# Gathering the experts' input rows in 64 and 464 slots instead of two halves of 264

### What does this kernel compute?

```python
hid = silu(x_e @ w_gate[e]) * (x_e @ w_up[e])   # 2048 -> 512, for the rows of expert e
out[rows of e] += weight * (hid @ w_down[e])    # 512 -> 2048
```

### What was edited?

The 528 slots are split into 64 and 464 instead of 264 and 264. The one-hot matrix is built in the same two parts. The first part is gathered ahead of expert 0. Of the 16 blocks of the second part, four are gathered ahead of expert 0's turn, two between its turn and its down products, and ten behind its down products, with the spreading of the slot table behind them; VectorE's and ScalarE's share of the work moves with them. In the order of loads, pairs 8 and 9 now go into slots 0 to 3 (read last by expert 0's down products), and pairs 10 and 11 into slots 4 to 7, which wait for the end of the gather. Some buffers in `r_c` change places.

```diff
-HX = NSLOT // 2
+GATHERED = (slice(0, WIN), slice(WIN, NSLOT))
...
-    out = FIRST_PAIRS + FIRST_PAIRS + ROW_SLOTS[0:4:2]
+    out = FIRST_PAIRS + FIRST_PAIRS + FIRST_PAIRS[0:2] + ROW_SLOTS[0:4:2]
     while len(out) < N_PAIR:
         out.append(out[len(out) - 6])
...
-            elif g < 8:
+            elif g < 10:
                 sp.wait_ge(main["used"], used_pair(g - 4))
-            elif g < 10:
+            elif g < 12:
                 sp.wait_ge(gath_full, 2 * KD)
             else:
                 sp.wait_ge(main["used"], used_pair(g - 6))
...
-        def gather(half):
-
-            cols = slice(half * HX, (half + 1) * HX)
+        def gather(half, first, n):
+
+            cols = GATHERED[half]
+            w = cols.stop - cols.start
             if half == 0:
-                pe.wait_ge(hot_ready, 3)
+                pe.wait_ge(hot_ready, 1)
                 pe.wait_ge(rows_lo, KD)
                 pe.wait_ge(rb_ready, 2)
-            else:
+            elif first == 0:
                 pe.wait_ge(rs_taken, 1)
+                pe.wait_ge(hot_ready, 2)
...
-            for k in range(KD):
+            for k in range(first, first + n):
...
-                out = ps[:, 4 + k % 4, 0:HX]
+                out = ps[:, 4 + k % 4, 0:w]
...
             mm.then_inc(sems["turned"], 1)
+            gap(1)
             if sems is main and e == 0:
-                spread_slots()
-            gap(1)
+                pe.wait_ge(pq_taken, 1)
             pe.wait_ge(sems["hid"], e + 1)
...
-        gather(0)
+        gather(0, 0, KD)
...
-                elif e == 0 and j == 3:
-                    gather(1)
...
             def gap(part):
                 if e:
                     units(e - 1, 4 + 2 * part, 2, main)
+                elif part == 0:
+                    gather(1, 0, 4)
+                else:
+                    gather(1, 4, 2)
...
         for e in range(E):
             main_expert(e)
+            if e == 0:
+                gather(1, 6, KD - 6)
+                spread_slots()
...
-        take_gather(0)
+        take_gather(0, 0, KD)
+        spread_hot(1)
...
-        take_gather(1)
+        take_gather(1, 0, 2)
...
+            else:
+                take_gather(1, 2, 2)
             take_hidden(e, main)
             if e:
                 add_unit(6, e - 1, main)
                 add_unit(7, e - 1, main)
-            build_sel(e, scol[:, e:e + 1], main)
+                build_sel(e, scol[:, e:e + 1], main)
+            else:
+                take_gather(1, 4, 2)
             dve.wait_ge(main["used"], PARTS * e + 8)
             take_y(e, main)
+            if e == 0:
+                take_gather(1, 6, KD - 6)
+                build_sel(e, scol[:, e:e + 1], main)
```

More of the change, by code:

```diff
@@ L189, in build @@
     pT = place("pT", [P, 2, TOK], F32, r_c + 20992)
-    rs_bc = place("rs_bc", [P, NSLOT], F32, r_c + 4096)
-    iota = place("iota", [P, NSLOT], F32, r_c + 6464)
-    onehot = place("onehot", [P, 3, NSLOT], F32R, r_c + 8832)
+    rs_bc = place("rs_bc", [P, NSLOT], F32, r_c + 7872)
+    iota = place("iota", [P, NSLOT], F32, r_c + 9984)
+    onehot = place("onehot", [P, 3, NSLOT], F32R, r_c + 1536)
     over = place("over", [P, E, 4], F32, r_c + 18432)
@@ L199, in build @@
     xwin = place("xwin", [P, 2, KD, WIN], F32, r_c)
-    ysb = place("ysb", [P, 2, 512], F32, r_c + 8192)
-    posb = place("posb", [P, 4, TOK], F32, r_c + 12288)
+    ysb = place("ysb", [P, 2, 512], F32, r_c + 12416)
+    posb = place("posb", [P, 4, TOK], F32, r_c + 8192)
     sgl = place("sgl", [P, F], F32, r_c + 16512)
@@ L937, in _ @@
             dense(n, 0, pT, 2)
-        def gather(half):
-            cols = slice(half * HX, (half + 1) * HX)
+        def gather(half, first, n):
+            cols = GATHERED[half]
+            w = cols.stop - cols.start
             if half == 0:
-                pe.wait_ge(hot_ready, 3)
+                pe.wait_ge(hot_ready, 1)
                 pe.wait_ge(rows_lo, KD)
                 pe.wait_ge(rb_ready, 2)
-            else:
+            elif first == 0:
                 pe.wait_ge(rs_taken, 1)
[L948 to L951, removed]
-            for k in range(KD):
+                pe.wait_ge(hot_ready, 2)
+            if first == 0:
+                for c in range(3):
+                    r = ROWS[c]
+                    mm = pe.matmul(ps[:, 3, 0:w], rb[0:r, c, :], onehot[0:r, c, cols].bitcast(F32), start=(c == 0), stop=(c == 2))
+                mm.then_inc(rs_full, 1)
+            for k in range(first, first + n):
                 i = half * KD + k
@@ L987, in turn_slots @@
         def turn_slots():
+            pe.wait_ge(rs_taken, 2)
             for c in range(3):
@@ L995, in spread_slots @@
         def spread_slots():
-            pe.wait_ge(pq_taken, 1)
             pe.wait_ge(gath_taken, 2 * KD)
@@ L1294, in take_slots, with take_spread @@
             act.activation(pqrow[0:4, :], ps[0:4, 3, 0:TOK], ACT.Copy).then_inc(pq_taken, 1)
+        def take_spread():
             for q in range(4):
@@ L1306, in _ @@
             take_y(e, main)
+            if e == 0:
+                take_spread()
         act.wait_ge(table_out, 16)
@@ L1648, in _, with spread_hot @@
         dve.wait_ge(hot_zero, 1)
[L1649 to L1656, removed]
+        def spread_hot(part):
+            cols = GATHERED[part]
+            for c in range(3):
+                r = ROWS[c]
+                last = dve.tensor_scalar(onehot[0:r, c, cols], iota[0:r, cols], pos[0:r, 0, c:c + 1], None, ALU.is_equal)
+            link(last)
+            for c in range(3):
+                r = ROWS[c]
+                last = stt(onehot[0:r, c, cols], iota[0:r, cols], pos[0:r, 1, c:c + 1], onehot[0:r, c, cols].bitcast(F32),
+                           ALU.is_equal, ALU.add)
+            link(last)
+            dve.tensor_copy(onehot[32:32 + NB, 2, cols], onehot[0:NB, 2, cols].bitcast(F32)).then_inc(hot_ready, 1)
+        spread_hot(0)
         dve.wait_ge(softmax_out, 1)
@@ L1670, in build_sel, with take_gather @@
             dve.tensor_tensor(sel[:, :], sel[:, :], seltmp[:, :], ALU.add).then_inc(sems["sel_ready"], 1)
[L1672 to L1677, removed]
+        def take_gather(half, first, n):
+            cols = GATHERED[half]
+            w = cols.stop - cols.start
+            if first == 0:
+                dve.wait_ge(rs_full, half + 1)
+                dve.tensor_copy(rs_bc[:, cols], ps[:, 3, 0:w]).then_inc(rs_taken, 1)
+                dve.wait_ge(rs_taken, half + 1)
+            for k in range(first, first + n):
                 dve.wait_ge(gath_full, half * KD + k + 1)
-                stt(xTs[:, k, cols], ps[:, 4 + k % 4, 0:HX], g2[:, k:k + 1], rs_bc[:, cols], ALU.mult, ALU.mult)\
+                stt(xTs[:, k, cols], ps[:, 4 + k % 4, 0:w], g2[:, k:k + 1], rs_bc[:, cols], ALU.mult, ALU.mult)\
                     .then_inc(gath_taken, 1)
-        take_gather(0)
+        take_gather(0, 0, KD)
+        spread_hot(1)
         link(dve.tensor_copy(offs[0:1, 0:E], off[0:1, :]))
```

### What did one profiled run look like?

One profiled execution on the slowest core, in us unless ns is written; L12 is line 12 of the kernel. 1 busy time (PEld: TensorE's weight loads), 2 busy tenths in 40 slices (PEclk: granted clock), 3 DMA queues, 4 the chain that ended last, 5 costly groups with the idle time before them and its releaser, 6 DMA issues. The chain is left out here.

```text
span 1496.0 us, 17840 instructions
## 1 busy us (share of the span) xinstructions
PE 1427.9 (95%) x7469; PEld 827.5 (55%) x7469; DVE 637.2 (43%) x1248; ACT 227.0 (15%) x383; POOL 127.2 (9%) x113
## 2 busy tenths in 40 slices
PE   9999999999999999999999999999999999997996
PEld 7888887899863343343334333433343334334996
DVE  5698854754552232223223322322232223226775
ACT  3000046733310000000000000000000000004342
POOL 1000002242000000000000000000000000000241
PEclk8999999999999999999999999999999999999998
DMA  9945340365479999999999999999999999996461
GB/s 270 309 155 202 122 113 1 97 172 175 191 302 412 424 428 427 429 427 427 427 428 428 427 428 429 427 426 427 428 428 428 427 428 428 427 424 189 133 173 63
DMA packets 122202, 482.63 MB, mean 323 GB/s; under 512 B 5241, under 2 KB 87713, under 8 KB 96610
## 3 DMA queue, kind: packets, MB, share of 16 engines
q1 hardware_dynamic: 120778, 475.45, 80.0%
q0 software_dynamic: 912, 2.89, 0.7%
q10 hardware_dynamic: 432, 3.15, 0.5%
HBM read 479.06 MB, written 3.42 MB: 323 GB/s over the span
## 5 line engine op out<-in xcount | busy, mean ns | idle before, releaser
L1012 PE MATMUL ps<-ring,xwin 128*64 128x512 f32 x1984 | 452.5, 597 | 25.5 <-DMA ring<-in_w_up_dram 25.5
L1738 DVE TENSOR_TENSOR hT<-hT,ps 128x528 f32<-128x528 f32 x256 | 171.6, 702 | 354.2 <-PE ps L976 350.8
L1012 PEld LDWEIGHTS ps<-ring,xwin 128*64 128x64 f32 x1984 | 140.6, 136 | 286.9 <-issue 286.9
L1034 PE MATMUL ps<-ring,hid 128*64 128x512 f32 x1024 | 236.6, 616 | 0.0
L700 PE MATMUL ps<-xT,ring 128*128 128x264 f32 x1024 | 232.4, 389 | 0.0
L700 PEld LDWEIGHTS ps<-xT,ring 128*128 128x128 f32 x1024 | 196.0, 192 | 33.8
L976 PE MATMUL ps<-sel,ysb 64*128 64x264 f32 x1024 | 184.8, 415 | 1.5 <-DVE ysb L1730 0.8
L976 PEld LDWEIGHTS ps<-sel,ysb 64*128 64x128 f32 x1024 | 103.5, 186 | 111.1 <-issue 100.6
L1034 PEld LDWEIGHTS ps<-ring,hid 128*64 128x64 f32 x1024 | 72.7, 141 | 146.9 <-issue 136.0
L647 POOL COPY xwin<-xTs 128x1024 f32 x31 | 32.4, 1046 | 837.9 <-PE ps L1012 819.4
L1287 ACT ACTIVATE sgl<-ps 64x512 f32<-64x512 f32 x32 | 18.8, 588 | 526.2 <-PE ps L1012 526.2
(11 more groups left out here) (341 smaller groups left out, 1272.5 us busy)
## 6 DMA issues: line engine op xcount, KB each, us to landing
ring<-in_w_gate_dram SPq DMA_DIRECT2D x64, 2048.0 KB, 16.0
ring<-in_w_up_dram SPq DMA_DIRECT2D x64, 2048.0 KB, 20.5
ring<-in_w_down_dram SPq DMA_DIRECT2D x64, 2048.0 KB, 18.2
ring<-in_w_in_dram SPq DMA_DIRECT2D x32, 512.0 KB, 8.7
ring<-in_w_in_dram SPq DMA_DIRECT2D x16, 1024.0 KB, 8.0
ring<-in_w_out_dram SPq DMA_DIRECT2D x16, 1024.0 KB, 5.8
ring<-in_w_pg_dram SPq DMA_DIRECT2D x16, 1024.0 KB, 5.9
ring<-in_w_ple_dram SPq DMA_DIRECT2D x2, 1024.0 KB, 4.8
```

The source lines that it names most:

```text
L1012: mm = pe.matmul(ps[part * WIN:(part + 1) * WIN, 0, :], window(k), weights(2 * j + part)[:, kk * F:(kk + 1) * F], start=(k == 0), stop=(k ...
L1034: mm = pe.matmul(ps[half * WIN:(half + 1) * WIN, 2 + b, :], hid[:, t, :], weights(8 + t)[:, q * 512:(q + 1) * 512], start=(t == 0), stop=( ...
L1738: dve.tensor_tensor(pair, pair, ps[:, b:b + 2, 0:TOK], ALU.add).then_inc(sems["added"], 1)
```

### How fast was the old version?

| | |
|---|---|
| median of 3 runs | 1497.32 us (1496.03 to 1501.69) |
| profiled execution's own time | 1497.86 us |
| its span | 1496.0 us |
| TensorE busy | 1427.9 us (95%) |
| VectorE busy | 637.2 us (43%) |
| ScalarE, GpSimd busy | 227.0 us, 127.2 us |
| DMA over the span | 482.63 MB, mean 323 GB/s |

### What was expected?

From expert 1 on the loads were taken to bound the kernel, the end moving with expert 1's start. The terms 7.9 - 2.6 + 1.0 - 0.7 made about 5.5 us later: 1502.5 us, range 1496 to 1508.

### Faster or slower?

The kernel now needs 0.86% more time.

The change makes the kernel slower: 1511.87 us median of 5 runs (1509.89 to 1516.69) against 1498.75 us for the kernel before (5 runs, two more than above; 1496.03 to 1501.69), a ratio of 1.0086 with a 95% interval of 1.0069 to 1.0104. The profiled execution has a span of 1509.7 us, 13.7 more than before.

A forecast was written before the change was run, and what follows sets the result against it.

The forecast's parts named there:

- The side: Whole kernel: about 5.5 us later; chances 0.06 faster by over 0.5%, 0.69 within, 0.25 slower by over 0.5%.
- What sets the end: Load stream from expert 1 on: its last standstill, waiting for expert 1's first products, sets the end, which moves with them.
- The new gap: Load stream: loads 10 and 11 wait for the gather's end; the same delay, not one on top.
- The floor of a matmul: First gather's 64-column matmuls: fixed part and weight load hold each near 0.10 us.
- 464 columns cost 7.9 us more: Second gather: from 11.64 us at 264 slots to an estimated 19.5 at 464 columns, 7.9 more.
- The first gather shrinks to about 9 us, 2.6 less: Gather ahead of expert 0, 64 columns: about 9 us, 2.6 less; in proportion about 3 us, 8.6 less.
- Expert 0 starts earlier, and its products have no term in the sum: Expert 0 and its w_down loads start earlier, but don't set the end; no size given.
- The exposed end of the gather, 1.0 us: Behind the gather's last matmul: VectorE's scaling exposed, 0.60 us a block for 264 columns, an estimated 1.0 for 464.
- the idle around expert 0's gating, 0.7 us gained: Around expert 0's gating: about 0.7 us of idle goes.
- The way to the other side: 64-column matmuls cost only their columns, TensorE at most level, fuller load stream takes up the stall at 460: 1495 us.

### Why was the prediction wrong?

The main cause of the loss is the split: the first part's 64-column matmuls bring TensorE's granted clock from 1.00 down to 0.50 and are hardly cheaper than the 264-column ones they replace (0.111 us instead of 0.122 at the full clock), while the second part costs all of its 464 columns (0.207 us a matmul). With the split alone put back to 264 and 264 the kernel took 1499.55 us, 1.0007 of the time before (0.9989 to 1.0025).

The prediction was 1502.5 us, within 1496 to 1508, and most likely no change of over 0.5%. The time is 1511.87 us. The side was right, and the forecast loss was less than half of the measured one.

- **What sets the end: right.** It said that the stream of loads stands still last at the load that waits for expert 1's first products, and that the end moves with it. That load goes out 13.77 us later and the span is 13.7 us longer. The new gap, in which the loads of expert 1's down weights wait for the end of the gather, was not on top of that, as forecast. All this holds with the new order of loads: with the old one put back, that load went out as long after the gather's start (72.97 us), and the end came 7 us later.
- **464 columns cost 7.9 us more: right.** The scales' matmuls take 2.73 us and the 16 blocks 1.037 each, which makes 19.3 us instead of 11.74, so 7.6. Left out was that this gather is cut into three pieces with other work between them: to the starts of what follows, and without the wait at its end, they take 20.0 us, 0.7 more.
- **The first gather shrinks to about 9 us, 2.6 less: this step failed.** It took 14.38 us, 2.7 more than the 264-column one. The floor of a matmul was well placed, 0.10 forecast and 0.111 measured. What failed is the silent assumption that the clock stays at 1.00: after about seven of 16 blocks it fell to half, and the blocks left came up to 1.07 us apart instead of 0.56, which makes 4.5 us (14.38 less 9.9). At the full clock the gather would have taken an estimated 9.9 us (0.95 for the scales, 16 blocks at the 0.558 of the first seven), 1.8 less than before.
- **Expert 0 starts earlier, and its products have no term in the sum: failed for the same reason.** It starts 3.1 us later than before, at the lower clock, and its gate and up products took 16.05 us instead of 13.89, 2.2 more. Together the clock takes an estimated 6.7 us. With the first gather's matmuls made 264 columns wide again, of which only 64 were used, the clock stayed at 1.00, and gather and products were 4.9 us shorter. In a kernel with 128 and 400 slots, the same instructions went from the start of the gather to expert 1 in 54.0 us in one execution, at the full clock, and in 62.2 in two others, at half.
- **The exposed end of the gather, 1.0 us, and the idle around expert 0's gating, 0.7 us gained: right.** The wait for VectorE's last block was 0.80 us, and the 0.65 us of idle is gone. The price behind the 1.0 was misread: 0.60 us a block is the pace at which TensorE handed blocks over; VectorE's own instruction takes 0.49 us at 264 columns and 0.70 at 464.
- **What it left out and what cancels.** A short dip of the clock to 0.83 lay in expert 0's down products before (8.61 us, 7.01 after) and lies in expert 1's first products now (5.28 us, 3.54 before): -1.6 and +1.7.

The sum by what was measured: 7.6 + 0.7 - 1.8 + 0.8 - 0.7 = 6.6, near the 5.5 forecast. Then 6.7 for the clock, 0.1 for the moved dip and 0.4 for a later start of the gather make 13.8, which is the 13.77 us.

**The way to the other side**, that narrow matmuls cost only their columns, and that a fuller stream then makes the kernel faster, is refuted at both widths: 64 and 128 columns each take 0.11 us at the full clock. The Trainium skill, "TensorE: Matmul & The Clock Gate", section "LDWEIGHTS (loading the stationary operand)", gives the load of a weight tile as its columns divided by 1.2, in ns, which is an estimate of 107 ns for 128 columns. In this trace the weight loads of the first gather start 111 ns apart at the full clock and 213 at half, each 0.19 and 0.33 us long (they overlap): the pace is near that estimate at the full clock alone.

### What carries over to other kernels?

A pass of matmuls that each take new weights may not get cheaper below some width (here 64 and 128 columns cost 0.11 us and 264 cost 0.12), so cutting such a pass in two can come near to buying a second pass. Price the clock with it: look for the granted clock in the stretch where narrow matmuls run back to back, since a busy engine at half the clock hands its slowness on to what follows. And where one resource's next free moment sets the end (here, the first products of expert 1), work that must come before it can be moved about, but it isn't hidden.

### What did the runs show of the hardware?

TensorE was busy for 8.00 of 8.00 us, in the kernel with 128 and 400 slots, with the clock at 1.00 in one execution, and for 10.00 of 10.00 us with the clock at 0.50 in another: its busy time does not tell its clock. With 64 columns the clock fell in both kernels that were profiled (the change, and the change with the old order of loads); with 128 columns it fell in two profiles of three; with 264 it stayed at 1.00 through the first gather in all three that were profiled. At 64 columns the matmuls' spacing nearly doubled with it, from 0.111 to 0.213 us. That spacing is far above what the columns account for: from 264 to 464 columns it grew from 0.122 to 0.207 us, which makes an estimated 0.03 us for 64. So what sets the floor slows with the clock too. The weight loads keep the same spacing, but no run took them away, so that they set the floor is not shown.
